# Reordering a hybrid layer's projections, last state tail, readout and second attention round

## The diff under test

The last two features of q move behind r and the gate feature. The last tail is drawn to places up to 0.70 instead of 0.89. The readout up to `kc1` is placed ahead of the second attention round, which now begins at 0.725, behind the last feature. The waits on the score banks follow the new order by a helper.

```diff
@@ -231,8 +231,8 @@
 
 
 
-REST_F = [18, 19, 14, 15, 16, 17, 0, 1, 2, 3, 13]
-KEPT, VALUED, QUERIES, SHIFTED = 0, 1, range(2, 6), range(6, 11)
+REST_F = [18, 19, 14, 15, 0, 1, 2, 3, 13, 16, 17]
+KEPT, VALUED, QUERIES, SHIFTED = 0, 1, (2, 3, 9, 10), range(4, 9)
 REST_STEPS = [(m, r) for m in range(len(REST_F)) for r in range(PIECES)] + [(len(REST_F), r) for r in range(3)]
 later = lambda m, lag: min((m + 1) * PIECES - 1 + lag, len(REST_STEPS) - 1)
 REST_PE = upto("z", len(REST_F))
@@ -1171,20 +1171,20 @@
 
 
 Z_SPAN = 0.72
-MIX = [(0.100, "loads"), (0.150, "store_v"), (0.266, "vt0"), (0.270, "vt1"), (0.275, "sc00"), (0.285, "lg00"), (0.300, "ex00"), (0.310, "sc10"),
-       (0.335, "dn00"), (0.340, "lg10"), (0.355, "pt00"), (0.360, "ex10"), (0.380, "dn10"), (0.395, "pt10"), (0.425, "sc01"), (0.435, "lg01"),
-       (0.445, "sc11"), (0.450, "ex01"), (0.450, "dn01"), (0.460, "lg11"), (0.475, "pt01"), (0.480, "ex11"), (0.500, "dn11"), (0.515, "pt11"),
-       (0.530, "pv00"), (0.540, "po00"), (0.560, "pv01"), (0.570, "po01"), (0.590, "pv10"), (0.600, "po10"), (0.620, "pv11"), (0.630, "po11"),
-       (0.660, "rho"), (0.680, "rk"), (0.690, "rs0"), (0.700, "mk0"), (0.720, "rs1"), (0.730, "mk1"), (0.742, "sg"), (0.747, "gy0"), (0.752, "gc0"),
-       (0.757, "bonus"), (0.767, "yb"), (0.772, "gy1"), (0.777, "gc1"), (0.781, "ty0"), (0.784, "ky0"), (0.786, "tc0"), (0.788, "kc0"),
-       (0.792, "gate"), (0.797, "gt"), (0.797, "high0"), (0.802, "ty1"), (0.806, "tc1"), (0.810, "ky1"), (0.815, "kc1"), (0.817, "low0"),
-       (0.817, "high1"), (0.817, "yk0"), (0.820, "low1"), (0.826, "yk1"), (0.835, "ya0"), (0.840, "ym0"), (0.844, "yq0"), (0.849, "yv0"),
-       (0.853, "yr0"), (0.858, "yn0"), (0.871, "ya1"), (0.873, "ym1"), (0.875, "yq1"), (0.880, "out0"), (0.882, "rw0"), (0.884, "yv1"),
-       (0.885, "yr1"), (0.886, "wb0"), (0.887, "rh0"), (0.896, "yn1"), (0.898, "rl0"), (0.941, "out1"), (0.946, "rw1"), (0.950, "wb1"),
+MIX = [(0.100, "loads"), (0.150, "store_v"), (0.262, "vt0"), (0.266, "vt1"), (0.270, "sc00"), (0.280, "lg00"), (0.295, "ex00"), (0.305, "sc10"),
+       (0.330, "dn00"), (0.335, "lg10"), (0.350, "pt00"), (0.355, "ex10"), (0.375, "dn10"), (0.390, "pt10"), (0.530, "rho"), (0.560, "rk"),
+       (0.570, "rs0"), (0.580, "mk0"), (0.600, "rs1"), (0.610, "mk1"), (0.620, "sg"), (0.630, "gy0"), (0.640, "gc0"), (0.650, "gy1"), (0.660, "gc1"),
+       (0.665, "ty0"), (0.670, "ky0"), (0.675, "tc0"), (0.680, "kc0"), (0.690, "ty1"), (0.700, "tc1"), (0.705, "ky1"), (0.710, "kc1"),
+       (0.725, "sc01"), (0.730, "lg01"), (0.735, "bonus"), (0.740, "ex01"), (0.745, "sc11"), (0.748, "yb"), (0.750, "lg11"), (0.760, "dn01"), (0.765, "ex11"),
+       (0.768, "gate"), (0.770, "gt"), (0.775, "pt01"), (0.785, "dn11"), (0.800, "pt11"), (0.805, "pv00"), (0.810, "po00"),
+       (0.815, "pv01"), (0.818, "po01"), (0.825, "pv10"), (0.830, "po10"), (0.842, "pv11"), (0.845, "po11"),
+       (0.850, "yk0"), (0.855, "ya0"), (0.857, "high0"), (0.860, "ym0"), (0.862, "low0"), (0.863, "high1"), (0.864, "low1"), (0.865, "yq0"), (0.870, "yv0"), (0.875, "yr0"), (0.877, "yk1"), (0.880, "yn0"),
+       (0.885, "ya1"), (0.888, "ym1"), (0.890, "yq1"), (0.893, "out0"), (0.895, "rw0"), (0.898, "yv1"),
+       (0.900, "yr1"), (0.902, "wb0"), (0.904, "rh0"), (0.906, "yn1"), (0.910, "rl0"), (0.941, "out1"), (0.946, "rw1"), (0.950, "wb1"),
        (0.955, "rh1"), (0.959, "rl1")]
 MIX.sort(key=lambda place: place[0])
 FIN_HEAD = (0.920, 0.930, 0.940, 0.950)
-REST_TAIL = 0.890
+REST_TAIL = 0.700
 steps_of = lambda kinds: [step for _, step in MIX if step.rstrip("01") in kinds]
 
 
@@ -1196,6 +1196,9 @@
 
 
 logits_of = lambda n: [f"{s}{n}" for s in ("logit", "max", "top", "neg", "gap")]
+SCORED = [step for step in steps_of(("sc", "pv", "rs", "ty"))]
+reader_of = lambda step: {"sc": "logit", "pv": "po", "rs": "mk", "ty": "tc"}[step[:2]] + step[2:]
+read_before = lambda step: reader_of(SCORED[SCORED.index(step) - 1])
 MIX_PE = steps_of(("sc", "pv", "rs", "gy", "bonus", "ty", "ky", "gate", "yk", "ya", "out"))
 MIX_ACT = [m for step in steps_of(("ex", "po", "sg", "gc", "gt", "yq", "yr", "rw", "rh")) for m in ([step, f"sink{step[2:]}"] if step[:2] == "ex" else [step])]
 MIX_DVE = [m for step in steps_of(("vt", "lg", "dn", "pt", "po", "mk", "yb", "tc", "kc", "ym", "yv", "yn", "wb", "rl"))
@@ -1516,16 +1519,16 @@
                                 tail_dve("ak1")
                                 after(rest_act, "copy0")
                             else:
-                                after(mix_dve, {(1, 0): "logit00", (0, 1): "logit10", (1, 1): "logit01"}[t, n])
+                                after(mix_dve, read_before(step))
                             after(rest_act, f"copy{QUERIES[2 * n + 1]}")
                             attention_scores(t, n)
                         if kind == "pv":
-                            after(mix_dve, {(0, 0): "logit11", (0, 1): "po00", (1, 0): "po01", (1, 1): "po10"}[t, n])
+                            after(mix_dve, read_before(step))
                             after(mix_dve, f"pt{t}1")
                             after(mix_dve, f"vt{t}")
                             probs_by_values(t, n)
                         if kind == "rs":
-                            after(mix_dve, "mk0" if t else "po11")
+                            after(mix_dve, read_before(step))
                             after(mix_pool, "rho")
                             for src, at_col in ((be, 0), (ka, PAIRS * CH)):
                                 for f, a, c in four_tiles:
@@ -1547,7 +1550,7 @@
                             mm.then_inc(mix_pe.mark(step), 1)
                         if kind == "ty":
                             after(mix_act, f"gc{t}")
-                            after(mix_dve, "tc0" if t else "mk1")
+                            after(mix_dve, read_before(step))
                             for h in range(HEADS):
                                 f, a = divmod(h, 2)
                                 for c in range(2):
@@ -1556,7 +1559,8 @@
                             mm.then_inc(mix_pe.mark(step), 1)
                         if kind == "ky":
                             after(mix_act, "gc1")
-                            after(mix_dve, "kc0" if t else "mk1")
+                            if t:
+                                after(mix_dve, "kc0")
                             for h in range(HEADS):
                                 f, a = divmod(h, 2)
                                 for c in range(2):
@@ -1580,7 +1584,7 @@
                             mm.then_inc(mix_pe.mark(step), 1)
                         if kind == "yk":
                             after(mix_dve, f"kc{t}")
-                            after(mix_dve, "tc1")
+                            after(mix_dve, reader_of(SCORED[-1]))
                             after(mix_act, "gt")
                             for f, a, c in four_tiles:
                                 mm = T.matmul(ps[tok64(c), y_bank(t) + a, f * HD:(f + 1) * HD], ky[t][tok64(c), quad(f, a) * CH:(quad(f, a) + 1) * CH],
@@ -1603,7 +1607,7 @@
                             if t:
                                 after(mix_act, "rw0")
                             else:
-                                tail_dve("kp1")
+                                after(mix_dve, reader_of(SCORED[-1]))
                             for f in range(PAIRS):
                                 mm = T.transpose(ps[:, TURNED, f * P:(f + 1) * P], y[t][:, f * P:(f + 1) * P], ident)
                             mm.then_inc(mix_pe.mark(step), 1)
@@ -1763,7 +1767,7 @@
                             if m in SHIFTED:
                                 o = S.activation(pre.shifted[:, m - SHIFTED[0], :], z_psum(m)[:, 1:], ACT.Copy, scale=col("mu")[:, f:f + 1])
                             else:
-                                dst = kT if m == KEPT else vf if m == VALUED else qT[:, m - QUERIES[0], :]
+                                dst = kT if m == KEPT else vf if m == VALUED else qT[:, QUERIES.index(m), :]
                                 o = S.activation(dst, z_psum(m), ACT.Copy)
                             o.then_inc(rest_act.mark(f"copy{m}"), 1)
                         for n in range(FETCHED, len(REST_F)):
```

## The computation

```python
h = rms_norm(x, norm_mix_g); z = h @ w_in            # r, k, v, w, a, g | q, k, v of attention
r, k, v, xw, xa, xg = token_shift(z[:RWKV_COLS])     # 512, 512, 512, 64, 64, 128 columns
g = sigmoid(xg) @ g_up
y = rwkv7_scan(r, decay, k, v, kk, a)                # state update per token, 8 heads x 64
y = (group_norm(y) + sum(r * k * r_k) * v) * g
att = swa_sink_attention(zq, zk, zv, sinks, rel_bias)   # window 128, 8 query heads on 2 kv heads
x = x + concat(y, att) @ w_out
x = x + square(relu(rms_norm(x) @ w_ff_up)) @ w_ff_down
x = x + rms_norm(p @ ple_proj) * sigmoid(x @ ple_gate);  return rms_norm(x)
```

## The kernel as it stood

| what | value |
|---|---|
| median of 3 runs | 871.3 us (866.85 to 883.6) |
| the profiled execution | 872.04 us, span of its slowest core 870.3 us |
| TensorE (PE) busy | 778.1 us, 89% of the span |
| VectorE (DVE), ScalarE (ACT), GpSimd (POOL) busy | 490.1, 428.3, 106.7 us |
| PE busy in 520 to 630 us, in stretches of 10 us | 9.8, 7.9, 6.5, 9.2, 8.0, 10.0, 10.0, 6.9, 9.3, 5.6, 7.7 us |

### Profiler output for the unedited kernel

One profiled execution on the slowest core, in us unless ns is written; L12 is line 12 of the kernel. 1 busy time (PEld: TensorE's weight loads), 2 busy tenths in 40 slices (PEclk: granted clock), 3 DMA queues, 4 the chain that ended last, 5 costly groups with the idle time before them and its releaser, 6 DMA issues.

```text
span 870.3 us, 34393 instructions; the slowest of 8 cores (857.8 to 870.3 us)
## 1 busy us (share of the span) xinstructions
PE 778.1 (89%) x15872; PEld 696.9 (80%) x15872; DVE 490.1 (56%) x810; ACT 428.3 (49%) x793; POOL 106.7 (12%) x215
## 2 busy tenths in 40 slices
PE   0788899998997998998999997898689999999995
PEld 0787788897887887887988897787579898989874
DVE  2564565566355455466567544834756565666566
ACT  2784383473373463563744721342555454545465
POOL 0032131140140140140130110113000000000000
PEclk9989999999898999999999899889889999999998
DMA  8822011020030030030013223005445656565752
GB/s 225 224 56 62 5 52 52 4 83 20 3 91 13 4 99 5 4 99 5 3 52 93 59 63 99 3 3 159 102 142 147 212 170 201 170 211 172 220 161 80
DMA packets 49323, 78.92 MB, mean 91 GB/s; under 512 B 3963, under 2 KB 35484, under 8 KB 49180
## 3 DMA queue, kind: packets, MB, share of 16 engines
q1 hardware_dynamic: 47280, 75.89, 29.6%
q10 hardware_dynamic: 1900, 0.84, 0.4%
HBM read 75.46 MB, written 1.64 MB: 89 GB/s over the span
## 4 chain that ended last, share of the span: by engine, by line
PE 70%; DVE 14%; issue 5%; ACT 4%; DMA 1%; SPq 1%; POOL 1%; ACTq 0%; DVEq 0%
PE pre_ps L483 7%; PE pre_ps L568 6%; PE pre_ps L485 5%; PE pre_ps L484 5%; PE pre_ps L1629 5%; PE pre_ps L1633 5%; PE pre_ps L1632 5%; PE pre_ps L1664 4%; PE pre_ps L1661 4%; PE pre_ps L1665 4%; PE pre_ps L630 2%; DVE pre_up L997 2%; DVE pre_ax L999 2%; DVE pre_xs L1033 2%; PE pre_ps L541 2%
## 5 line engine op out<-in xcount | busy, mean ns | idle before, releaser
L483 PE MATMUL pre_ps<-pre_h_hi,pre_w_hi 128*128 128x256 f32 x576 | 182.9, 318 | 4.8 <-issue 2.2
L484 PE MATMUL pre_ps<-pre_h_lo,pre_w_hi 128*128 128x256 f32 x576 | 166.3, 289 | 1.5 <-issue 1.5
L485 PE MATMUL pre_ps<-pre_h_hi,pre_w_lo 128*128 128x256 f32 x576 | 166.1, 288 | 1.3 <-issue 1.3
L483 PEld LDWEIGHTS pre_ps<-pre_h_hi,pre_w_hi 128*128 128x128 f32 x576 | 112.7, 196 | 14.9 <-DVE pre_w_lo L880 3.8
L485 PEld LDWEIGHTS pre_ps<-pre_h_hi,pre_w_lo 128*128 128x128 f32 x576 | 113.5, 197 | 2.4 <-issue 2.4
L484 PEld LDWEIGHTS pre_ps<-pre_h_lo,pre_w_hi 128*128 128x128 f32 x576 | 113.7, 197 | 2.1 <-issue 2.1
L1956 DVE TENSOR_TENSOR w_first<-raw,w_first 128x1024 fp32r<-128x1024 f32 x55 | 67.0, 1221 | 30.6 <-ACT w_first L1748 30.5
L1748 ACT ACTIVATE w_first<-raw 128x1024 fp32r<-128x1024 f32 x55 | 57.9, 1054 | 42.9 <-PE pre_ps L1629 39.8
L568 PE MATMUL pre_ps<-pre_xs,pre_ax 32*32 32x32 f32 x5120 | 57.1, 196 | 21.2 <-DVE pre_ax L999 14.2
L568 PEld LDWEIGHTS pre_ps<-pre_xs,pre_ax 32*32 32x32 f32 x5120 | 50.5, 107 | 30.6 <-DVE pre_ax L999 19.3
L729 ACT ACTIVATE pre_shifted<-pre_ps,par 128x256 f32<-128x256 f32 x72 | 33.9, 471 | 69.2 <-PE pre_ps L485 69.2
(11 more groups left out here) (298 smaller groups left out, 1828.5 us busy)
## 6 DMA issues: line engine op xcount, KB each, us to landing
raw<-in_w_ff_up SPq DMA_DIRECT2D x32, 512.0 KB, 3.8
raw<-in_w_ff_down SPq DMA_DIRECT2D x32, 512.0 KB, 4.4
pre_xt<-in_x_t SPq DMA_DIRECT2D x8, 1024.0 KB, 5.4
pre_xt<-in_w_in SPq DMA_DIRECT2D x11, 512.0 KB, 4.3
raw<-in_w_out SPq DMA_DIRECT2D x8, 512.0 KB, 6.0
raw<-in_w_gate SPq DMA_DIRECT2D x8, 512.0 KB, 3.7
pre_cum<-in_x SPq DMA_DIRECT2D x7, 512.0 KB, 4.7
pre_kkr<-in_x SPq DMA_DIRECT2D x7, 512.0 KB, 4.0
```

Of the source, the lines that this page charges most:

```text
L483: T.matmul(dst, wh, hi[:, k, :], start=(k == 0), stop=False)
L484: T.matmul(dst, wh, lo[:, k, :], start=False, stop=False)
L485: mm = T.matmul(dst, wl, hi[:, k, :], start=False, stop=(k == DK - 1))
```

## Expected

TensorE bounds the stretch up to the last feature, a four-engine chain the gap behind. The gap's 20 + 7 + 15 = 42 us instead of 36, plus 1 us ahead, give about +7 us: 878 us, range 868 to 887.

## On the chip

The kernel now needs 0.82% more time.

The changed kernel takes 876.3 us in the median of 10 runs, the kernel before 870.8 us in 10 runs beside it. The ratio, which leaves disturbed runs out, is 1.0082 (95% interval 1.0064 to 1.0101): 0.8% slower, some 7 us. The profiled execution took 875.77 us.

A forecast was written before the change was run, and what follows sets the result against it.

The forecast's parts named there:

- The total, +7 us and 878 us: Whole kernel: about 7 us slower than the kernel before, 878 us; within 2% of it with chance 0.84.
- Ahead of the last feature: +1 us: Features up to the last one: TensorE gains about 9 us of readout and tail, loses about 7 us of attention; counted +1 us.
- The last value product 20 us after the last feature: Second attention round: last transposes start 12 to 13 us after the last feature, then four value products take about 2.3 us apiece.
- The first weights hold ScalarE, 7 us from the last value product to the square of the readout: Behind the round: output weights load only then, and their first two splits precede the square on ScalarE, some 7 us.
- 15 us from the square to the projection: End of the gap: from the square of the readout's norm to the output projection, 15 us as before.
- The way to 862 us: Strongest way to a faster kernel: TensorE's 9 us of waits among features vanish and weights land early; about 862 us.

## Afterwards

### Why the time was right and two of its steps were not

**Main cause.** The kernel is 0.8% slower (876.3 against 870.8 us) because the second attention round now runs alone behind the last feature. The gap between the last feature and the output projection of the recurrent half grew from 36.2 to 47.0 us (medians of eight cores), more than the 7.0 us that the features gained (84.5 to 77.5 us). The round waits from engine to engine, TensorE is idle for 15.5 us of the gap instead of 10.2, its granted clock falls to 0.50, the lower of its two levels of 1.2 and 2.4 GHz, and the weights that come next may only be loaded once the round is over. The runs show this from both sides. With the tail drawn together alone, and the round left among the features, the time did not move (ratio 0.9990). With the clock held up by extra matmuls in TensorE's waits and the weights loaded some 10 us earlier, the changed kernel fell from a ratio of 1.0082 to 1.0012, and the gap from 47.0 to 41.6 us. What is left of the longer gap, 5.4 us by subtraction, is put down to the round's chain of waits itself, which no run took out alone; the shorter features pay for it.

**The total, +7 us and 878 us.** It held, but partly by luck: the ratio is 7 us, and it is the sum of two steps that missed in opposite directions. The features were forecast 1 us longer and came out 7.0 us shorter; the gap was forecast 6 us longer (42 us instead of 36) and came out 10.8 us longer, 47.0 us. In these traces the two add up to 3.8 us by medians and 5.4 us by means, less than the 7 us of the times.

**"Ahead of the last feature: +1 us".** Wrong, also in sign. The reasoning was that the readout and tail that moved in weigh a little more than the attention that moved out. The features became 7.0 us shorter. TensorE's idle time there fell by 1.9 us and what the granted clock took by 5.2 us (6.8 to 1.6). The forecast counted matmuls and left the clock out, though the trace of the kernel before showed it: 0.83, 0.71 and 0.73 in three stretches of 10 us among the features. Drawing the tail together brought the clock's part down as far (1.7 us in the median), but left 10.2 us idle and 82.7 us in all; the rest came with the swap. No run parted the readout's move from the new order of the features.

**The last value product 20 us after the last feature.** It came at 24.1 us. The chain was read rightly: its small steps have their lengths of before, and the last transposes began 13.5 us after the last feature where 12 to 13 were forecast. But the four value products were sized at the 1.25 us they took among the features. The first took 1.4 to 2.4 us on the eight cores and the other three 2.4 us each, at a granted clock of 0.50. With the clock held up by the extra matmuls they took 1.32 us and the last ended at 20.6 us, which is the forecast. The Trainium skill, "TensorE: Matmul & The Clock Gate", Part 1 (the HAM clock gate), says that the slow level is the default and activity releases it. This trace agrees: the level fell after a stretch with 4.72 of 10 us busy, and work that nobody needed, put into the waits, kept it up (mean granted clock of the gap 0.92 on the slowest core, 0.75 without it).

**The first weights hold ScalarE, 7 us from the last value product to the square of the readout.** Right: 7.4 us in the median, 6.4 on four cores and 8.3 to 9.1 on the other four, and in the chain 6.0 us of DMA (5 were forecast for the first load). But the loads are not alone there. With them issued some 10 us earlier the same time was 6.5 us in the median and the kernel measurably no faster (1.0091 against 1.0082, each inside the other's interval), since the readout's products, the first of them at the low clock, then set it. With the clock up as well it was 5.0 us.

**15 us from the square to the projection.** Right: 15.1 to 16.3 us on the eight cores, 15.0 to 15.7 before.

**The way to 862 us.** It needed TensorE's waits among the features to vanish and weights that land early. The features did gain 7.0 us, but mostly from the clock: TensorE's waits there fell only from 9.1 to 7.2 us. With early weights and the clock held up the kernel only came level with the one before.

### What to carry to other kernels

Here a chain of small steps was cheapest where matmuls that need nothing from it stood beside it: moved behind the last of them it paid its waits in full, and its own matmuls at the lower clock as well. So size a moved step by a row taken at the clock it will meet, and read the granted clock of both places, not the busy time alone. Where two waits end close together, as the slow products and the late load did here, taking away one shows less than its share; try both together before calling either harmless.

### What was not expected

More work made the kernel faster: with ten extra matmuls on TensorE in the gap, and nothing else changed, the ratio went from 1.0082 to 1.0050. And four loads of 512 KB issued back to back landed in 7.5 us in the median in both kernels, yet in the changed kernel the square behind them came 6.4 us after the last value product on four cores of the chip and 8.3 to 9.1 us on the other four. With the loads issued earlier all eight cores were at 6.3 to 6.5 us. Why the loads were later on four cores stays open.
